# Weight panels stored as blocks of 512 KB, four rows of 4 KB a partition, in an eight-core hybrid decoder layer

### Which function is being tuned?

```python
h = rms_norm(x, attn_norm)
c_q, kv_a, q_s, k_s, v_s, q_m, gates = split(h @ w_in)     # gates: 3 x 1024 columns
o_mla, o_swa, o_mem = three attention branches              # 512 columns each
g = sigmoid(gates + b_gate)
y = g[0] * (o_mla @ w_o_mla) + g[1] * (o_swa @ w_o_swa) + g[2] * (o_mem @ w_o_mem)
x = x + y @ w_out
h = rms_norm(x, mlp_norm)
x = x + square(relu(h @ w_up)) @ w_down
return rms_norm(x, final_norm)
```

### Which lines change?

The panels from the query projection on are stored as `[panel][k][partition][1024]`: four blocks of 512 KB, in each of which the 128 rows of 4 KB follow each other without gaps. A transfer reads, for each partition, one row of 4 KB from each of the blocks that it covers: four for a panel ahead of the MLP, two for an MLP half. The order and the bytes of the transfers, what arrives in which part of a slot, and their semaphores and waits are as before. The first three pieces of the last panel, which were stored as blocks of 512 KB already (`w_last`), are now read from the same array as the rest of `w_down`.

```diff
-GAP = D
+        def tiled(buf):
+            return buf.rearrange("p (k n) -> p k n", n=D)
...
             def load(n, half_after=None):
                 name = PANELS[n]
                 if before(n):
                     sp.wait_ge(panel_used, max(m for m in range(n) if slot(m) == slot(n)) + 1)
-                src = a[name] if isinstance(name, str) else a[name[0]][name[1]]
-                width = WIDTH.get(name, PANEL) if n < MLP0 else PANEL // 2
-                sp.dma_start(slot_of(name)[:, 0:width], (src if n < MLP0 else src[0])[:, 0:width]).then_inc(slot_in[slot(n)], 16)
+                if name in WIDTH:
+                    sp.dma_start(slot_of(name)[:, 0:WIDTH[name]], a[name]).then_inc(slot_in[slot(n)], 16)
+                    return
+                tiles, blocks = tiled(slot_of(name)), a[name[0]][name[1]].rearrange("k p n -> p k n")
+                first = 4 if n < MLP0 else 2
+                sp.dma_start(tiles[:, 0:first, :], blocks[:, 0:first, :]).then_inc(slot_in[slot(n)], 16)
                 if half_after:
                     sp.wait_ge(*half_after)
                 if n >= MLP0:
-                    sp.dma_start(slot_of(name)[:, width:], src[1][:, 0:width]).then_inc(half_in[slot(n)], 16)
+                    sp.dma_start(tiles[:, 2:4, :], blocks[:, 2:4, :]).then_inc(half_in[slot(n)], 16)
...
+                    dst = slot_of(name)[:, lo:hi]
                     if n == len(PANELS) - 2:
-                        src = a["w_down"][name[1]][piece][:, 0:HPANEL]
+                        dst, src = tiled(dst), a["w_down"][name[1]][2 * piece:2 * piece + 2].rearrange("k p n -> p k n")
+                    elif parts[0][1] == WHOLE:
+                        src = a["w_down"][name[1]][piece]
                     else:
-                        src = a["w_last"][piece] if parts[0][1] == WHOLE else a["w_last_cols"][LAST_COLS.index(parts[0][1])]
+                        src = a["w_last_cols"][LAST_COLS.index(parts[0][1])]
...
 def panels(w):
     k, n = w.shape
-    return np.ascontiguousarray(w.reshape(k // 512, 4, P, n).transpose(0, 2, 1, 3)).reshape(k // 512, P, 4 * n)
+    return np.ascontiguousarray(w).reshape(k // 512, 4, P, n)
...
-def spaced(w):
-    return np.concatenate([w, np.zeros((*w.shape[:-1], GAP), np.float32)], -1)
...
-        "w_q": spaced(panels(np.stack([w_qs, w_qm], 2).reshape(D, D))),
+        "w_q": panels(np.stack([w_qs, w_qm], 2).reshape(D, D)),
...
-        "w_up": spaced(parted(np.concatenate([panels(i["w_up"][0][:, D * n:D * n + D]) for n in range(FF // D)]), 2)),
-        "w_down": spaced(parted(w_down[:-1], 2)), "w_last": parted(w_down[-1, :, 0:3 * D], 3),
+        "w_up": np.concatenate([panels(i["w_up"][0][:, D * n:D * n + D]) for n in range(FF // D)]),
+        "w_down": w_down,
```

More of the change, by code:

```diff
@@ L394, in _ @@
                 for piece, (lo, hi, parts) in enumerate(PIECES[n == len(PANELS) - 1]):
+                    dst = slot_of(name)[:, lo:hi]
                     if n == len(PANELS) - 2:
-                        src = a["w_down"][name[1]][piece][:, 0:HPANEL]
+                        dst, src = tiled(dst), a["w_down"][name[1]][2 * piece:2 * piece + 2].rearrange("k p n -> p k n")
+                    elif parts[0][1] == WHOLE:
+                        src = a["w_down"][name[1]][piece]
                     else:
-                        src = a["w_last"][piece] if parts[0][1] == WHOLE else a["w_last_cols"][LAST_COLS.index(parts[0][1])]
+                        src = a["w_last_cols"][LAST_COLS.index(parts[0][1])]
                     sp.wait_ge(*landed_for(n, piece))
-                    sp.dma_start(slot_of(name)[:, lo:hi], src).then_inc(last_in[n - len(PANELS)][piece], 16)
+                    sp.dma_start(dst, src).then_inc(last_in[n - len(PANELS)][piece], 16)
             sp.wait_ge(out_ready, 1)
@@ L1445 @@
         "w_cq": blocks(w_in[:, :QL]),
-        "w_q": spaced(panels(np.stack([w_qs, w_qm], 2).reshape(D, D))),
-        "w_gate": spaced(np.concatenate([panels(gates[:, b]) for b in range(3)])),
-        "w_o": spaced(np.concatenate([panels(i[n][0]) for n in ("w_o_mla", "w_o_swa", "w_o_mem")])),
-        "w_out": spaced(panels(i["w_out"][0])),
-        "w_up": spaced(parted(np.concatenate([panels(i["w_up"][0][:, D * n:D * n + D]) for n in range(FF // D)]), 2)),
-        "w_down": spaced(parted(w_down[:-1], 2)), "w_last": parted(w_down[-1, :, 0:3 * D], 3),
-        "w_last_cols": w_down[-1, :, 3 * D:].reshape(P, 2, 2, HALF // 2).transpose(2, 0, 1, 3).reshape(2, P, HALF),
+        "w_q": panels(np.stack([w_qs, w_qm], 2).reshape(D, D)),
+        "w_gate": np.concatenate([panels(gates[:, b]) for b in range(3)]),
+        "w_o": np.concatenate([panels(i[n][0]) for n in ("w_o_mla", "w_o_swa", "w_o_mem")]),
+        "w_out": panels(i["w_out"][0]),
+        "w_up": np.concatenate([panels(i["w_up"][0][:, D * n:D * n + D]) for n in range(FF // D)]),
+        "w_down": w_down,
+        "w_last_cols": w_down[-1, 3].reshape(P, 2, 2, HALF // 2).transpose(2, 0, 1, 3).reshape(2, P, HALF),
         "w_mla": np.concatenate([
```

### What does the profiler show before the change?

The page is one execution under the profiler, slowest core; times in us unless marked ns, Lnnn a source line. Parts: engine busy times, 40 slices in busy tenths (PEclk is TensorE's granted clock), DMA queues, the critical chain, the costliest instruction groups (busy, mean ns, idle before and its releaser), DMA issues.

```text
span 227.2 us, 2852 instructions; the slowest of 8 cores (224.2 to 227.2 us)
## 1 busy us (share of the span) xinstructions
PE 205.5 (90%) x1193; PEld 116.8 (51%) x1193; DVE 73.2 (32%) x138; ACT 58.5 (26%) x118; POOL 6.9 (3%) x14
## 2 busy tenths in 40 slices
PE   7969999999439999999999979999899999878793
PEld 7769889998113355447543322333463363245442
DVE  0389689946502338653620022010100100010002
ACT  4477699405000125241531111300101001001002
POOL 2000100031200000000000000000000000000000
PEclk9999999999857999999999998888888888888887
DMA  6999999999999999999999999999999999999971
GB/s 179 300 296 336 339 329 344 346 339 349 336 329 343 346 338 343 352 335 343 346 320 330 351 343 340 335 332 342 339 351 317 313 316 333 326 345 340 295 242 46
DMA packets 9494, 72.83 MB, mean 321 GB/s; under 512 B 1240, under 2 KB 1657, under 8 KB 3082
## 3 DMA queue, kind: packets, MB, share of 16 engines
q1 hardware_dynamic: 9248, 72.49, 95.4%
q10 hardware_dynamic: 234, 0.17, 0.2%
HBM read 72.40 MB, written 0.26 MB: 320 GB/s over the span
## 4 chain that ended last, share of the span: by engine, by line
PE 51%; DMA 42%; DVE 3%; issue 1%; ACT 1%; SPq 0%; ACTq 0%; DVEq 0%
PE ps L445 24%; DMA ring<-w_down 23%; DMA ring<-w_q 9%; PE ps L486 5%; PE ps L488 5%; PE ps L487 5%; DMA ring<-w_up 4%; DMA ring<-w_mk_first 3%; DMA ring<-w_last 3%; PE ps L794 2%; PE ps L454 1%; DVE w_lo L1084 1%; PE ps L780 1%; PE ps L739 1%; PE ps L670 1%
## 5 line engine op out<-in xcount | busy, mean ns | idle before, releaser
L454 PE MATMUL ps<-ring,uT 128*64 128x256 f32 x256 | 35.8, 440 | 4.5 <-DMA ring<-w_down 3.5
L445 PE MATMUL ps<-ring,own 128*64 128x512 f32 x128 | 32.0, 644 | 7.1 <-DMA ring<-w_q 7.1
L445 PE MATMUL ps<-ring,h2T 128*64 128x512 f32 x128 | 35.2, 704 | 1.3 <-DMA ring<-w_up 1.0
L454 PEld LDWEIGHTS ps<-ring,uT 128*64 128x64 f32 x256 | 20.6, 156 | 19.7 <-issue 4.1
L445 PEld LDWEIGHTS ps<-ring,own 128*64 128x64 f32 x128 | 9.1, 147 | 24.2 <-issue 16.9
L445 PEld LDWEIGHTS ps<-ring,h2T 128*64 128x64 f32 x128 | 10.0, 155 | 22.3 <-issue 21.0
L1352 DVE TENSOR_SCALAR u<-ps,rs 128x512 f32<-128x512 f32 x4 | 3.0, 752 | 50.1 <-PE ps L445 50.1
L1049 ACT ACTIVATE uT<-ps 128x512 f32<-128x512 f32 x4 | 2.4, 597 | 60.5 <-PE ps L853 60.5
L1084 DVE TENSOR_TENSOR w_lo<-ring,w_hi 128x1024 fp32r<-128x1024 f32 (+1 forms) x12 | 13.4, 1154 | 5.2 <-ACT w_hi L906 5.2
L906 ACT ACTIVATE w_hi<-ring 128x1024 fp32r<-128x1024 f32 (+1 forms) x12 | 11.5, 998 | 8.1 <-PE ps L488 3.8
L445 PE MATMUL ps<-ring,oT 128*64 128x512 f32 x48 | 11.0, 598 | 0.5 <-issue 0.5
(11 more groups left out here) (231 smaller groups left out, 257.5 us busy)
## 6 DMA issues: line engine op xcount, KB each, us to landing
ring<-w_up SPq DMA_DIRECT2D x16, 1024.0 KB, 21.0
ring<-w_down SPq DMA_DIRECT2D x14, 1024.0 KB, 9.4
ring<-w_gate SPq DMA_DIRECT2D x6, 2048.0 KB, 25.0
ring<-w_o SPq DMA_DIRECT2D x3, 2048.0 KB, 27.7
ring<-w_q SPq DMA_DIRECT2D x2, 2048.0 KB, 21.1
ring<-w_out SPq DMA_DIRECT2D x2, 2048.0 KB, 23.5
ring<-w_mv SPq DMA_DIRECT2D x2, 1024.0 KB, 15.8
xT<-xT SPq DMA_DIRECT2D x2, 1024.0 KB, 20.7
```

The source lines that it names most:

```text
L445: ins = pe.matmul(acc[TOK * half:TOK * half + TOK, :], act_of(k), w[:, k, HALF * half:HALF * half + HALF], start=first and k == 0, stop=la ...
L454: ins = pe.matmul(DOWN[c][TOK * half:TOK * half + TOK, :], act, w[:, half, :], start=False, stop=stop)
```

### What were the times without the change?

| | us, where no other unit stands |
|---|---|
| time, median of 3 runs | 227.88 (227.76 to 232.36) |
| span of the profiled execution, its slowest core | 227.2 |
| spans of its eight cores | 224.2 to 227.2 |
| TensorE busy (slowest core) | 205.5 |
| VectorE busy | 73.2 |
| ScalarE busy | 58.5 |
| transfers of 1 MB of the panels that the change touches | `w_up` 16, `w_down` 14 |
| transfers of 2 MB of them | `w_gate` 6, `w_o` 3, `w_q` 2, `w_out` 2 |
| moved by DMA | 72.83 MB, mean 321 GB/s |

### What happened to the run time?

The kernel now needs 2.0% more time.

The kernel after took 232.84 us (median of 6 runs, 232.31 to 234.07), beside 231.13 us (227.76 to 232.36, 6 runs) for the kernel before. The ratio, 1.0198 (95% interval 1.0155 to 1.0242), leaves out disturbed executions, which the median of before includes. Timed again beside the kernel before, in a comparison of its own, the kernel after took 233.21 us against 227.91 us: 1.0228 (1.0182 to 1.0274). The change costs about 2%, some 5 us.

What follows compares the result with a forecast made beforehand. The prediction took the weight stream as the bound; its one term, transfer rate (1% is 1.7 us), was expected within 1% of the present, giving 227.6 us, no change, range 222.5 to 233.0.

Steps and rivals of the forecast that it cites:

- What bounds the kernel: From 60 to 200 us the weight stream sets the end, DMA share 0.99 to 1.00; TensorE follows, waiting for data.
- The step that failed: First gm and w_mk_first loads, already 4 KB rows, reached 401 GB/s, so 4 KB packets seemed no limit at 339.
- the one term of the sum: Transfer rate of the affected panels, 58.7 MB in about 173 us: 1% is 1.7 us; expected within 1% of present.
- The second reason: Steady rate flat at 337 to 340 GB/s with 16 KB or 8 KB rows, suggesting a limit outside the packets.
- the third observation: w_last pieces, 512 KB blocks of 4 KB rows, arrive at 331 GB/s with share 0.99, against 337 to 339 before.
- The rival: Shorter packets from blocks 512 KB apart cost 6% of rate over 173 us: 10 us, 238 us; slower by over 2%: 0.19.

### Why was the prediction wrong?

The prediction was 227.6 us, no change; the kernel after is 2.0 to 2.3% slower than the kernel before, 233.21 against 227.91 us where both were timed side by side.

**The main cause is that the packets are shorter and more.** The same 72.83 MB travel in 18,326 packets in place of 9,494, and the stream moves at 330 GB/s in place of 340. With rows cut to 4 KB in place and nothing else changed, gaps kept, the kernel took 233.59 us against 227.72 (ratio 1.0244, 1.0185 to 1.0303). With the gaps alone taken away it took 228.06 against 227.72 (1.0005, 0.998 to 1.003). The remaining part of the change, blocks 512 KB apart, isn't needed to explain the measured time. Spread over the packets that were added, the loss is about 10 ns for each. The last column takes the two ends of the 95% interval of each ratio; 10 ns lie in all five:

| | packets more, each engine | us more | ns a packet | by the ratio's interval |
|---|---|---|---|---|
| 4 KB in the panels from the query projection to the output projection only | 312 | 2.63 | 8.4 | 6.2 to 12.1 |
| the kernel after, second timing | 552 | 5.30 | 9.6 | 7.5 to 11.3 |
| rows cut to 4 KB in place | 552 | 5.87 | 10.6 | 7.6 to 12.5 |
| blocks of 4 KB rows, with gaps | 552 | 6.86 | 12.4 | 9.4 to 14.8 |
| rows cut to 2 KB in place | 1,448 | 13.97 | 9.6 | 9.1 to 10.6 |

These 10 ns are an average between rows of 16 and 8 KB and rows of 4 or 2 KB, not a law for every length. The rates of a stretch, as means of eight cores, show it. From 60 to 120 us nearly all packets of the kernel before have 16 KB, from 120 to 180 us nearly all have 8 KB, and the rate shows no fall:

| packets | GB/s |
|---|---|
| 16 KB (kernel before; gaps taken away) | 340.6; 337.3 |
| 8 KB (kernel before; gaps taken away; 4 KB in the early panels only) | 338.6; 341.0; 339.9 |
| 4 KB (the kernel after and the cut kernels) | 328 to 332 |
| 2 KB | 316.8; 316.0 |

A sixteenth of 340 GB/s moves 4 KB in 193 ns, a sixteenth of 330 GB/s in 199 ns. That is 6 ns more for half a packet more, against 8 KB rows, or three quarters, against 16 KB rows: 12 or 8 ns a packet. At 10 ns a packet, 8 KB rows would be 1.3% slower than 16 KB rows, some 4 GB/s. The two kernels that have both lengths went down by 2.0 and up by 3.7 GB/s, so a small cost isn't ruled out, but none is seen.

**What bounds the kernel: right.** The prediction said that the weight stream sets the end, because the DMA share is 0.99 to 1.00 from 60 to 200 us, and that 1% of rate would be 1.7 us of the end. The mean rate of the eight cores fell by 3.1% from 60 to 120 us and by 2.5% from 120 to 180 us; 2.8% times 1.7 us is 4.8 us, and about 5.3 us came. It holds even for what is lost while the chain of waits runs through TensorE: 4 KB packets in the panels up to the output projection alone cost 2.6 us (ratio 1.0126). An engine on the chain at some time hides nothing of a queue that never pauses and must move a fixed number of bytes. The loss arises before 180 us: by then the kernel after had moved about 1.3 MB less a core (58.4 against 59.7 MB, means of eight), 3.9 us at 332 GB/s, of the 4.5 us by which the mean span of its cores was longer (229.8 against 225.3 us). From 180 to 215 us, where each half panel is issued when an earlier one has arrived, the deficit doesn't grow: 330.2 GB/s before, 332.5 after, 329.5 with rows cut to 4 KB in place, and only 309.6 with 2 KB.

**The step that failed: "4 KB packets by themselves do not seem to be a limit at 339".** By it the one term of the sum, the change of rate, was put at nothing; it was 2.8% less, and the kernel took 5.3 us more. The step rested on one slice of 0.6 us with 401 GB/s at 3 us, on one core. Its neighbours are 253, 377, 273 and 164 GB/s, and in the same slice the other seven cores, which read such rows too, stood at 274 to 400; the mean of all eight is 337. The row of that core (us, busy time and instructions of each engine, granted clock, DMA share, GB/s):

```profile
3.00:3.60 0.60, 0.60 (x5) 0.60 (x5) 0.00 (x0) 0.55 (x2) 0.00 (x0) 1.00 1.01 401
```

That shows what engines can reach for a moment, not what 4 KB packets do in a stream that runs for 200 us.

**The second reason, a rate that is the same for rows of 16 KB and of 8 KB, was read rightly and carried too far.** The traces above bear it out. But that two long lengths make no difference doesn't say that a shorter one makes none: between 8 and 4 KB the rate falls by 3%. The rate was also not as flat as said. From 180 to 200 us, with 8 KB packets and the engines as busy, the core that was read had 322 GB/s, and the eight cores 330.2 in the mean:

```profile
180.00:200.00 20.00, 18.36 (x102) 7.96 (x98) 1.34 (x2) 0.60 (x1) 0.00 (x0) 0.81 0.99 322
```

So the third observation, 331 GB/s while 512 KB pieces of 4 KB rows arrive at the end, could speak neither for nor against them: panels with 8 KB rows had no more just before, and from 200 to 215 us the mean is 330.5 before and 334.2 in the kernel after.

**The rival was right in that shorter packets cost rate, and too large.** It named shorter packets from blocks 512 KB apart; the blocks aren't needed, since the same packets without them lost as much. It took 320 GB/s from the stretch of 12 to 24 us, for 10 us. That stretch also holds other small transfers, and it reads 319 GB/s in the kernel after, where the layout of its panels is the same. The rate of a stretch of pure 4 KB packets is 330.

The Trainium skill, page "DMA: Bandwidth & Descriptors", section "Why small descriptors are slow (HBM only)", names a fixed overhead for each packet. Between 8 and 2 KB these runs agree, with about 10 ns; that 16 KB rows are no faster than 8 KB rows isn't explained by such an overhead alone. The page also puts packetization, the joining of consecutive descriptors, down as worth it only at 256 B or less. No run here joins descriptors: they make the rows themselves longer, and rows of 8 and 16 KB in place of 4 KB were worth 2.3%.

The same page, section "Latency and other measured facts", tells of copies within the chip's memory in which per-partition row pitches of 2 MiB and more lost rate, and a pitch of 4 MiB had it restored by 4 KiB of padding. In this kernel, taking the gap of 4 KB away, so that rows of 16 and 8 KB touch each other, changed nothing (ratio 1.0005); no run here has pitches as large as the page's from partition to partition.

What stays open: whether the 10 ns pass in the DMA engine, in what feeds it, or at the memory while all cores read at once; one core reading alone wasn't tried. Open, too, is what holds the rate at 340 GB/s with 8 and 16 KB packets, and at 330 from 180 us on. From 60 to 215 us 4 KB packets run at about 330 in every stretch, so whether their cost adds to each packet or is a limit of its own at that length isn't shown. And the block layout with gaps took 234.58 us, 1.0294 (1.0229 to 1.0358); a cost of about half a per cent for the hops among blocks is neither shown nor ruled out.

### What carries over to other kernels?

Where a DMA queue is busy all the time and sets the end, count packets as well as bytes. Here cutting rows from 16 and 8 KB to 4 KB cost 3% of the rate, and to 2 KB 7%, or about 10 ns for each packet that an engine got more, also while another engine was on the chain of waits. Stretches with rows of 8 KB moved no less than those with rows of 16 KB (338.6 to 341.0 against 337.3 to 340.6 GB/s), and a gap behind the rows was worth nothing. Before a peak of one short slice on one core is used as proof that something costs nothing, look at the same slice on the other cores.

### What did the runs show that was not expected?

- Some 10 ns for each added packet were visible beside a transfer of 193 ns: 8.4 to 12.4 ns in five comparisons, from 312 to 1,448 packets more an engine. Between 16 and 8 KB rows nothing of it is seen.
- With 2 KB packets the DMA share of the slowest core still reads 1.00 to 1.02 at 314 to 317 GB/s, as it did at 340 GB/s with long ones. Here the share tells that engines have packets, not how well they use the time.
